# A bidirectional retention and state-space encoder layer on 8 cores: where the scan's halves are exchanged, when the last states are copied, and where the next norm begins

**Trace summary.** How to read it: one execution, slowest core, us unless ns; L and a number is a source line. 1 busy time by engine, 2 the same in 40 slices (tenths; PEclk the granted TensorE clock), 3 DMA queues, 4 the chain that set the end, 5 groups by cost and what they waited for, 6 DMA issues and landing times.

```text
span 2939.4 us, 39850 instructions; the slowest of 8 cores (2919.1 to 2939.4 us)
## 1 busy us (share of the span) xinstructions
PE 2459.5 (84%) x12936; PEld 1212.4 (41%) x12936; DVE 1829.6 (62%) x2338; ACT 1279.4 (44%) x1929; POOL 867.5 (30%) x975
## 2 busy tenths in 40 slices
PE   0186866597977799989987987699989989999998
PEld 0143423254533344434444633344434444444443
DVE  7954788545444597778545544498678545763762
ACT  1244333555444454245355444455245254552541
POOL 3002265422054433133122053333133121331330
PEclk9698988798998799999998998799999999999999
DMA  8248655358441451322478410441332574513212
GB/s 88 68 90 214 121 74 69 108 195 275 172 66 39 162 189 65 127 110 99 167 256 289 164 51 12 158 179 72 115 117 78 200 234 153 179 72 115 75 53 95
DMA packets 126056, 379.68 MB, mean 129 GB/s; under 512 B 20928, under 2 KB 59456, under 8 KB 110016
## 3 DMA queue, kind: packets, MB, share of 16 engines
q1 hardware_dynamic: 86320, 343.07, 33.4%
q0 software_dynamic: 39536, 34.07, 8.4%
HBM read 311.32 MB, written 119.26 MB: 146 GB/s over the span
## 4 chain that ended last, share of the span: by engine, by line
PE 71%; DVE 11%; ACT 6%; issue 6%; DMA 5%; POOL 0%; DVEq 0%; SPq 0%; ACTq 0%; POOLq 0%
PE ph L1807 30%; PE ph L1788 15%; PE ph L1616 6%; PE ph L1749 5%; PE ph L1559 3%; PE ph L1526 3%; DVE big L1167 2%; ACT big L897 1%; PE ph L1732 1%; DMA x_s<-big 1%; DVE big L1317 1%; PE ph L1499 1%; PE ph L1500 1%; PE ph L1664 1%; ACT big L915 1%
## 5 line engine op out<-in xcount | busy, mean ns | idle before, releaser
L1807 PE MATMUL ph<-big 128*128 128x512 bf16 x4224 | 924.0, 382 | 23.0 <-DMA big<-wU_s 21.5
L1807 PEld LDWEIGHTS ph<-big 128*128 128x128 bf16 x4224 | 415.7, 98 | 530.2 <-issue 39.4
L1788 PE MATMUL ph<-big 128*128 128x512 bf16 x2112 | 456.8, 379 | 0.0
L1443 DVE SCALAR_TENSOR_TENSOR big<-ph,big 128x1023 f32<-128x1023 f32 x264 | 338.3, 1281 | 136.8 <-ACT big L1015 70.3
L1616 PE MATMUL ph<-big 128*128 128x512 bf16 x1152 | 314.0, 424 | 9.5 <-DVE big L1298 8.9
L1788 PEld LDWEIGHTS ph<-big 128*128 128x128 bf16 x2112 | 206.6, 98 | 249.2
L766 POOL TENSOR_TENSOR big<-big 128x1023 bf16<-128x1023 f32 x66 | 155.9, 2362 | 318.2 <-ACT big L990 318.2
L730 POOL TENSOR_TENSOR big<-big 128x512 bf16<-128x512 f32 x96 | 129.4, 1348 | 405.3 <-DVE big L1298 405.0
L689 POOL TENSOR_SCALAR big<-big 128x1 f32<-128x1 f32 x144 | 44.1, 306 | 635.7 <-ACT big L997 379.6
L1298 DVE TENSOR_TENSOR big<-ph,big 128x512 f32<-128x512 f32 x192 | 128.4, 685 | 138.2 <-ACT big L885 120.1
L997 ACT ACTIVATE big<-big 128x1024 bf16<-128x1024 f32 x48 | 50.7, 1057 | 352.7 <-DVE big L1426 352.7
(11 more groups left out here) (192 smaller groups left out, 3474.2 us busy)
## 6 DMA issues: line engine op xcount, KB each, us to landing
big<-wU_s SPq DMA_DIRECT2D x66, 1024.0 KB, 4.7
big<-x SPq DMA_DIRECT2D x96, 512.0 KB, 6.5
x_s<-big SPq DMA_DIRECT2D x48, 512.0 KB, 5.0
big<-x_s SPq DMA_DIRECT2D x48, 512.0 KB, 3.7
y<-big SPq DMA_DIRECT2D x48, 512.0 KB, 2.7
big<-wD_s SPq DMA_DIRECT2D x3, 5632.0 KB, 22.3
big<-s5sum_s SPq DMA_DIRECT2D x6, 2048.0 KB, 13.1
big<-s5far_s SPq DMA_DIRECT2D x6, 2048.0 KB, 10.8
```

The source lines that it names most:

```text
L1443: vector.scalar_tensor_tensor(out=A_[:, vg, p + 1:p + 1 + n], in0=z[:, 0:n], scalar=cw[:, ch, 0:1], in1=A_[:, vg, p + 1:p + 1 + n], op0=AL ...
L1788: inst = tensor.matmul(pbf(down_bank(i) + hf), lhsT=lhsT, rhs=wdn[:, c, hf * 512:(hf + 1) * 512], start=c == 0, stop=c == NCT - 1)
L1807: inst = tensor.matmul(ph[u % 2 * 2 + vg][:, hf * 512:(hf + 1) * 512], lhsT=wup[n % NWU][:, kt, vg, (c % 2) * 128:(c % 2 + 1) * 128], rhs= ...
```

**Starting point.**

| | us |
|---|---|
| median of 3 runs | 2956.87 |
| lowest and highest run | 2950.21, 3293.95 |
| the profiled execution, time on the device | 2940.89 |
| span of the profiled execution, slowest core (core 2) | 2939.4 |
| span of the other seven cores | 2919.1 to 2938.7 |

**Task.**

```python
h = _rms_norm(x, norm_mix)
q, k, v, g, u = split(h @ w_in)              # 5 x 512 columns
ret = _retention(q, k, v, g, gn_gain)        # 4 heads, chunked, both directions
ssm = _s5(u, ...)                            # complex scan, both directions, GELU, GLU
x = x + concatenate([ret, ssm]) @ w_out
h = _rms_norm(x, norm_ffn)
z = h @ w_up                                 # 1024 -> 5632
z = conv3(z)                                 # depthwise, along the sequence
x = x + (gelu(gate) * val) @ w_down          # 2816 -> 1024
y = _rms_norm(x, norm_final)
```

**Patch.** Four things are changed.

- SyncE stores half 0 of the states right after the y store of tile 4 (and the residual load that goes with it), and waits for that store and loads half 1 after the y store of tile 5. Both stood after tile 6. The carry steps of VectorE move so that the last one of half 0 comes after the addition of tile 5: `CARRY_AT` has 6, 8, 8, 6 steps at tiles 2 to 5, where it had 8, 8, 8, 4 at tiles 3 to 6.
- In the second half tiles 9 to 12 have 7 carry steps each (8, 8, 8, 4 before), tile 8 has 12 across steps (18 before), units 39 to 42 have 7 and unit 43 has 8 (6 each before).
- The copies m = 4 to 7 come after the square of tile 13 instead of tile 14.
- The squares, reciprocal roots and scalings of the next sequence's tiles 0 and 1 stand between those of tiles 14 and 15 of outproj on ScalarE, GpSimd and VectorE, and the transposes of tile 0 on TensorE stand before the last transposes of outproj.

```diff
-ACROSS_AT = {0: 12, 1: 12, 7: 12, 8: 18}
-CARRY_AT = {3: 8, 4: 8, 5: 8, 6: 4, 9: 8, 10: 8, 11: 8, 12: 4}
+ACROSS_AT = {0: 12, 1: 12, 7: 12, 8: 12}
+CARRY_AT = {2: 6, 3: 8, 4: 8, 5: 6, 9: 7, 10: 7, 11: 7, 12: 7}
@@ sp_ffn
             for i in TILES[0]:
                 store_y(i)
-            if sc is not None:
-                sync.wait_ge(*v_scan[sc, 0, len(SCAN) - 1, 3])
-                sync.dma_start(out=sx_half(0), in_=ctab...).then_inc(*st_sh(sc))
-                sync.wait_ge(*st_sh[sc])
-                sync.dma_start(out=ctab..., in_=sx_half(1)).then_inc(*l_sh[1](sc))
+                if i == 4 and sc is not None:
+                    sync.wait_ge(*v_scan[sc, 0, len(SCAN) - 1, 3])
+                    sync.dma_start(out=sx_half(0), in_=ctab...).then_inc(*st_sh(sc))
+                if i == 5 and sc is not None:
+                    sync.wait_ge(*st_sh[sc])
+                    sync.dma_start(out=ctab..., in_=sx_half(1)).then_inc(*l_sh[1](sc))
@@ pool_program
                 for i in range(16):
                     rstd(gpsimd, a_ss2[s, i], g_rs2(s, i), 2, i)
-                if s < NSEQ - 1:
-                    for i in range(AHEAD):
-                        rstd(gpsimd, a_ss[s + 1, i], g_rs(s + 1, i), 0, i)
+                    if s < NSEQ - 1 and i >= 14:
+                        rstd(gpsimd, a_ss[s + 1, i - 14], g_rs(s + 1, i - 14), 0, i - 14)
@@ act_outproj
                     if i > 0:
                         scalar.wait_ge(*a_ss2[s, i - 1])
+                    if i == 15 and s < NSEQ - 1:
+                        scalar.wait_ge(*a_ss[s + 1, 0])
                     scalar.activation(out=junk2, in_=x1[i % 3], func=AF.Square, ...)
+                if s < NSEQ - 1 and i in (14, 15):
+                    act_sq(scalar, s + 1, i - 14)
@@ act_ffn
-                    if s < NSEQ - 1 and i == 14:
+                    if s < NSEQ - 1 and i == 13:
                         for m in range(4, 8):
                             act_fs(scalar, s + 1, m)
@@ dve_outproj
-            if s < NSEQ - 1:
-                for i in range(AHEAD):
-                    dve_hb(vector, s + 1, i)
+                if s < NSEQ - 1 and i >= 15:
+                    dve_hb(vector, s + 1, i - 15)
@@ dve_ffn
                 if NCT + 17 <= u <= LASTU:
-                    scan(1, "across", 6)
+                    scan(1, "across", 8 if u == LASTU else 7)
@@ pe_norm
-                if i < 16:
-                    (wait for v_hb, transposes of tile i)
+                if (1 if s > 0 else 0) <= i < 16:
+                    norm_transpose(tensor, s, i)
@@ pe_outproj
+                if i == 17 and s < NSEQ - 1:
+                    tensor.wait_ge(*v_x1[s, 14, 1])
+                    norm_transpose(tensor, s + 1, 0)
                 if i >= 2:
                     (wait for v_hb2, transposes of tile i - 2)
```

More of the change, by code:

```diff
@@ L602, in sp_ffn @@
                 store_y(i)
-            if sc is not None:
-                sync.wait_ge(*v_scan[sc, 0, len(SCAN) - 1, 3])
-                sync.dma_start(out=sx_half(0), in_=ctab[:, 0:8192].bitcast(F32).rearrange("p (r n) -> p r n", r=2)).then_inc(*st_sh(sc))
-                sync.wait_ge(*st_sh[sc])
-                sync.dma_start(out=ctab[:, 0:8192].bitcast(F32).rearrange("p (r n) -> p r n", r=2), in_=sx_half(1)).then_inc(*l_sh[1](sc))
+                if i == 4 and sc is not None:
+                    sync.wait_ge(*v_scan[sc, 0, len(SCAN) - 1, 3])
+                    sync.dma_start(out=sx_half(0), in_=ctab[:, 0:8192].bitcast(F32).rearrange("p (r n) -> p r n", r=2)).then_inc(*st_sh(sc))
+                if i == 5 and sc is not None:
+                    sync.wait_ge(*st_sh[sc])
+                    sync.dma_start(out=ctab[:, 0:8192].bitcast(F32).rearrange("p (r n) -> p r n", r=2), in_=sx_half(1)).then_inc(*l_sh[1](sc))
             for n in range(NPAIR + NWU, 2 * NPAIR):
@@ L834, in act_sq @@
             elif s > 0:
+                scalar.wait_ge(*a_ss2[s - 1, 14])
+            if s > 0 and i == 1:
                 scalar.wait_ge(*a_ss2[s - 1, 15])
@@ L978, in act_outproj @@
                     scalar.activation(out=h2T[:, :, t * 128:(t + 1) * 128], in_=pbb(4 + t % 2).rearrange("p (k t) -> p k t", k=8), func=AF.Copy).then_inc(*a_h2T(s, t))
-            if s < NSEQ - 1:
-                for i in range(AHEAD):
-                    act_sq(scalar, s + 1, i)
         def act_ffn(scalar, s):
@@ L1503, in pe_setup, with norm_transpose @@
                 tensor.matmul(out[:, 240:256], lhsT=identf[0:16, 0:16], rhs=diagD[0:16, g, :], start=False, stop=True).then_inc(*p_tap(g))
+        def norm_transpose(tensor, s, i):
+            tensor.wait_ge(*v_hb[s, i])
+            if i >= 2:
+                tensor.wait_ge(*done_by(a_hT, v_hT, i)[s, i - 2])
+            for kt in range(8):
+                inst = tensor.transpose(out=pbb(i % 2)[:, kt * 128:(kt + 1) * 128], in_=hbs[i % 2][:, kt * 128:(kt + 1) * 128], identity=ident)
+            inst.then_inc(*p_tr(s, i))
         def pe_norm(tensor, s):
```

**Predicted.** TensorE's matmuls bound the FFN almost everywhere, so edits pay only where TensorE stands still, at three places per seam. 15.7 + 17.6 + 0.4 - 1.0 = 32.7 us off the median 2956.9 gave 2924, range 2904 to 2946.

**Outcome.** The edit saved 1.0% of the run time.

| | kernel before | changed kernel |
|---|---|---|
| median of 4 runs | 2975.93 us | 2924.65 us |
| lowest and highest run | 2950.21, 3293.95 | 2921.76, 3081.15 |
| ratio of the undisturbed runs | 1 | 0.9898, 95% interval 0.9874 to 0.9921 |

The change saves 1.0%, some 30 us: faster than before beyond the interval, and the same by the bound of two per cent. Some executions of either kernel run in a slower state, with a lower granted clock on the cores of a die, and the ratio leaves them out, which is why it isn't the quotient of the two medians. The time forecast was 2924.0.

A forecast was written before the change was run, and what follows sets the result against it.

The forecast's parts named there:

- Part 1, the exchange: Mid FFN, two seams: block 13 lands 6.5 and 6.4 us earlier, plus 2.8 us of clock; 15.7 us gained.
- three legs: SyncE's queue up to block 13: store and y(5); residual load 8, half 1, y(6); residual load 9, block 13; 30.1 (27.1) us.
- The across steps: VectorE, units 39 to 42: one more step each delays tile 7's last contraction step; 0.5 us per FFN, 1.0 lost.
- Part 2, the copies: End of FFN: `Ubh` loads issued 9.6 us earlier, so the GLU begins 9.9 and 7.7 us sooner; 17.6 us gained.
- TensorE hardly stops: s5out at the end of FFN: four banks are filled at the full clock until tile 15's scaling ends.
- Part 3, the norm: Outproj into norm: first v product could start 4.4 us earlier, but gain only 0.2 each, 0.4 together; bounds -0.5 and +4.4 each.
- So the third product starts when it did: Norm: tile 2's copy stands behind tile 4's square, whose load lands no earlier; value 0.2 us each.
- neither of which moves: Norm: the 1 MB `h2T` store and 1 MB of u weights ahead of tile 4 stay where they were in the queue.
- A: FFN: the stall goes entirely, reads running at over 400 GB/s; 27.2 us from the exchange, total time 2913; chance 0.12.
- B: Norm gains in full because tile 4 lands when issued earlier; 8.4 us more, total gain 41, time 2916; chance 0.10.
- C: FFN: block 13 lands when it did, so the exchange brings nothing; total gain 17, time 2940; chance 0.13.
- D: FFN: legs take 46.5 us, block 13 lands 10 us later in both FFNs; 20 lost, time 2960; chance 0.05.

The follow-up runs named there:

- exchange_alone: Kernel before with only the exchange of half 0 and half 1 and its carry and across step lists; 0.9932 of the kernel before, median 2938.62 us.
- copies_alone: Kernel before with only the copies m = 4 to 7 moved behind the square of tile 13; 0.9928 of the kernel before, median 2935.1 us.
- both_filled: Changed kernel, tile 4 of x and up block 13 requested earlier, unused matmuls in four short TensorE waits; 0.9811 of the kernel before, median 2892.48 us.
- norm_alone: Kernel before with only the norm's part of the change; 1.0012 of the kernel before, median 2955.6 us.
- norm_undone: Changed kernel with outproj and norm as before, exchange and early copies kept; 0.9884 of the kernel before, median 2925.25 us.
- change_again: The changed kernel timed again, unaltered; 0.9888 of the kernel before, median 2928.24 us.
- block13_first: Changed kernel with up block 13 requested right after tile 6's y store, ahead of tile 9's residual load; 0.9858 of the kernel before, median 2911.51 us.

**Why the total was right and one of its terms wrong.**

**Part 1, the exchange.** Forecast 15.7, less 1.0 for the across steps, 14.7; measured in exchange_alone, which holds both, 14.5. The mechanism held: three legs, block 13 behind y(6), and a wait that stays. From the store's issue to block 13 the legs took 27.8 and 27.9 us on core 3, forecast 30.1 and 27.1 (the terms as listed, with two handovers, add up to 30.5 and 27.5). Leg by leg in FFN 0: 9.0, 11.8 and 7.0; FFN 1: 8.9, 12.4 and 6.6. The store's leg was sized too long (13.1 and 10.4 forecast; y(5) landed 7.8 us after its own issue) and the other two 0.2 to 1.7 us too short. The Trainium skill ("DMA: Bandwidth & Descriptors", Anatomy of one DMA) came to 23 us and no stall as an estimate; its figures are stated there for DMAs issued by GpSimd, these are SyncE's, and the trace doesn't agree.

Inside the term two misses nearly cancel. The gaps were to shrink by 12.9 us and shrank by 14.8 on the mean of the cores (14.3 in exchange_alone). The clock was to give back 2.8, all of it at the shorter wait, and gave back 1.2 (1.0): 4.4 us were lost to it before and 3.2 are lost now, as it still falls after most of the waits, of 3.9 and 4.2 us on the mean where about 6 and 2.5 were forecast. The rule that I used, a fall only after 4.5 us, was read from one stall of 12.48 us, and the earlier trace rows can't say what a shorter one does. That the sum came out is luck to that extent.

**The across steps.** Forecast 1.0. TensorE's down-projection waits 0.2 us in the whole span. In exchange_alone gaps and clock give 15.3 and the stage 14.5; whether the 0.8 between them are these steps isn't shown.

**Part 2, the copies.** Forecast 17.6, measured 16.2. `Ubh` and y(14) left the path, and tile 15's scaling is the gate. The term was 1.4 too large because of one number: 17.8 us from ScalarE's first copy to the GLU, taken from a place where all four banks had been full for long and the clock was back by the time it mattered. "TensorE hardly stops" was the step behind it: the banks were filled at the full clock, and then TensorE stood 2.47 us for the copy. In the profiled execution the way from first copy to GLU is 1488.83 - 1469.39 = 19.4: about 15 products are 0.1 us slower each. It isn't so on every core: where the clock holds, it is 17.8 again. The mean in copies_alone is 18.7 and 18.5, which is 1.5 over 17.8 in both seams together and about what the term is off by. both_filled, which keeps TensorE busy there, is back at 17.8 and 18.0.

**Part 3, the norm: the wrong step.** Forecast a gain of 0.2 at each seam, "So the third product starts when it did", with a lower bound of -0.5 each. Measured: -2.6 and -2.4, and -2.9 and -1.8 in norm_alone. What the step said of the queue held: tile 4's square came 12.0 and 11.9 us after the last `h2T` store, 11.8 and 11.7 before, and the head start of 4 us turned into a wait for the copy of tile 2. What it left out is what TensorE does in a wait that it did not have before. The clock fell in 6.7 us of it, and the third product, which had taken 1.89 us at the full clock, took 3.57. The bound was worked out from when work could start, and no row on how fast it would run went into it, although lay beside it with the same fall. That is 1.5 and 1.8 us of the loss. The rest has a second cause: the last store of `h2T` was to stay where it was ("neither of which moves"), but it is issued 0.8 and 0.4 us later after the last outproj product, and with it tile 4 lands later. norm_undone takes that back. So the steps added ahead of the last copy cost several times the 0.1 us that was forecast for them; which of them does it isn't shown.

**The sum.** The stages give 30.7 - 5.0 = 25.7 us where the ratios give 30 (23 to 37) and 33 (27 to 39) of 2957; the forecast was 32.7. The first interval holds both 25.7 and 32.7, the second misses 25.7 by 1.5. Of the difference between stages and ratios, 4 to 7 us, nothing is located: stages without an edit (outproj, the heads) vary by 1 to 4 us from one profiled execution to another. The profiled execution of the kernel before, at 2940.89, was also 6 us quicker than the quickest of its timed ones (2946.86), while that of the changed kernel was an ordinary one. The total was thus met closely with a term wrong by 5 us, from a start, the median of three runs, that was itself uncertain by several us: the mechanism of the two large terms held, and the closeness is luck.

**The rivals.** A (no stall left): TensorE stands ahead of block 13 on every core of the changed kernel, 2.3 to 5.9 us at each of the two places, 1.4 to 6.0 in change_again. Only block13_first comes near it. B (the norm gains in full): excluded, it loses; the condition of B, tile 4 landing early, had to be made by moving the request. The Trainium skill (same page, Queues, rings and completion order) says that completion isn't first in, first out for one issuing engine; its example is a small DMA that uses one of the 16 DMA engines beside a large one, a case that these seams don't have. In the traces of these kernels tile 4 never overtook the weights ahead of it on any core, also where it was requested 2.2 us sooner after the store, and moving its request ahead of them moved its landing, from some 12 us after the store's issue to 0.4. C (block 13 lands when it did) and D (later): excluded by the same gaps, 9.0 to 12.8 us before.

**Open.** Which of the added steps delays the last store of `h2T`, and where the 4 to 7 us above lie.

**What to carry to other kernels.**

An engine that is let go earlier but then waits for the same late transfer isn't just no faster: TensorE's clock falls in the new wait and the next work runs at half speed (1.5 to 1.8 us a seam here), so price such an edit below nothing, or move the transfer first. Before work is moved earlier, read the issuing queue as a list: each wait for a landing between two requests starts a new leg, and a request that needs nothing of that landing belongs ahead of it (5 us a seam here, for a changed order of two lines). Split a change of some 1% by the time between fixed marks on all cores, since ratios with intervals of 0.4% can't tell its parts.

**What the runs showed of the hardware that was not expected.**

- A wait of TensorE of 3.5 us, with work resumed and the granted clock still 1.00, was followed by 0.50 within 2 us; the loss was 1.5 and 1.7 us. It is not so each time: of the 32 gaps at block 13 in the two profiles of the changed kernel, eight, of 1.4 to 3.8 us, cost under 0.2 us, and the others, of 2.6 to 6.0 us, cost 1.3 to 2.9. Behind 2.47 us of waiting at s5out the products were 0.21 us apart for some 3 us.
- Matmuls without use in a wait kept the clock on 14 of 16 places: 1.89 us instead of 3.57 for the product behind it.
- With loads alone the DMA moved 434 GB/s in the last window ahead of block 13, while a y store of 0.5 MB behind a store or load of 2 MB landed 7.7 to 9.9 us after its issue.
